# Attention stage: the value product of a block ahead of the last share of gate steps

**Profiler page.** How to read it: one execution, slowest core, us unless ns; L and a number is a source line. 1 busy time by engine, 2 the same in 40 slices (tenths; PEclk the granted TensorE clock), 3 DMA queues, 4 the chain that set the end, 5 groups by cost and what they waited for, 6 DMA issues and landing times. The chain is left out here.

```text
span 1874.5 us, 25922 instructions
## 1 busy us (share of the span) xinstructions
PE 1739.9 (93%) x10828; PEld 1615.5 (86%) x10828; DVE 720.3 (38%) x1418; ACT 599.5 (32%) x1106; POOL 411.0 (22%) x254
## 2 busy tenths in 40 slices
PE   5899995989899999978999898999999999999997
PEld 2699994778778877757999898999989999999996
DVE  2412115546667778753445463111211121112235
ACT  3322113244455656532243353201210121012311
POOL 1545532000000000000244453221222122212421
PEclk9899997799999999987999999999999999999998
DMA  9344425211110100122532222111111111111422
GB/s 294 90 102 116 120 79 159 80 51 46 41 42 27 42 23 27 50 90 74 180 96 68 66 94 57 46 46 53 49 35 45 48 54 36 45 49 54 125 68 58
DMA packets 205768, 137.14 MB, mean 73 GB/s; under 512 B 44629, under 2 KB 201473, under 8 KB 205609
## 3 DMA queue, kind: packets, MB, share of 16 engines
q1 hardware_dynamic: 195755, 123.06, 23.0%
q10 hardware_dynamic: 9894, 12.39, 2.0%
HBM read 115.82 MB, written 21.92 MB: 73 GB/s over the span
## 5 line engine op out<-in xcount | busy, mean ns | idle before, releaser
L2116 POOL TENSOR_TENSOR ff_lo<-ff_raw,ff_hi 128x1024 fp32r<-128x1024 f32 x56 | 136.9, 2447 | 490.8 <-ACT ff_hi L1932 490.8
L1235 PE MATMUL gate_ps<-h_hi,gate_w_cut 128*128 128x344 f32 x768 | 227.4, 344 | 12.1 <-ACT gate_sum L1356 9.6
L1235 PEld LDWEIGHTS gate_ps<-h_hi,gate_w_cut 128*128 128x128 f32 x768 | 141.3, 193 | 17.9 <-ACT gate_sum L1356 9.6
L2293 PE MATMUL ff_acc<-h_hi,ff_hi 128*128 128x344 f32 x672 | 142.6, 321 | 0.6 <-DVE relu_c L2442 0.6
L2293 PE MATMUL ff_acc<-h_lo,ff_hi 128*128 128x344 f32 x672 | 142.6, 320 | 0.0
L2293 PE MATMUL ff_acc<-h_hi,ff_lo 128*128 128x344 f32 x672 | 141.9, 319 | 0.0
L1329 ACT ACTIVATE prob<-scores,bias 128x640 f32<-128x640 f32 (+7 forms) x192 | 106.0, 558 | 102.7 <-DVE bias L1397 55.3
L1932 ACT ACTIVATE ff_hi<-ff_raw 128x1024 fp32r<-128x1024 f32 x56 | 58.6, 1051 | 227.8 <-DMA ff_raw<-in_w_ff_dram 227.8
L2293 PE MATMUL ff_acc<-f_hi,ff_lo 128*128 128x344 f32 x576 | 123.3, 323 | 5.6 <-issue 5.6
L1424 DVE TENSOR_TENSOR p_lo<-pT,p_hi 128x512 fp32r<-128x512 f32 (+1 forms) x148 | 101.4, 686 | 66.7 <-ACT p_hi L1340 66.2
L2293 PE MATMUL ff_acc<-f_hi,ff_hi 128*128 128x344 f32 x576 | 123.4, 323 | 2.2 <-issue 2.2
(11 more groups left out here) (376 smaller groups left out, 3939.4 us busy)
## 6 DMA issues: line engine op xcount, KB each, us to landing
ff_raw<-in_w_ff_dram SPq DMA_DIRECT2D x56, 512.0 KB, 4.1
wa_rest<-in_w_ada_dram SPq DMA_DIRECT2D x16, 1024.0 KB, 5.3
gate_spill<-gate_sum SPq DMA_DIRECT2D x48, 172.0 KB, 1.9
gates<-gate_spill SPq DMA_DIRECT2D x16, 516.0 KB, 4.9
wa<-in_w_ada_dram SPq DMA_DIRECT2D x8, 1024.0 KB, 9.9
gate_w_raw<-in_w_in_dram SPq DMA_DIRECT2D x16, 512.0 KB, 4.1
w_raw<-in_w_in_dram SPq DMA_DIRECT2D x30, 256.0 KB, 6.4
xt<-in_x_prompt_dram ACTq DMA_DIRECT2D x4, 1024.0 KB, 9.3
```

The source lines that it names most:

```text
L1235: last = pe.matmul(gps[:, 0:CH], gw_cut[:, 1 - u % 2, a, k], h[:, k, c * CH:(c + 1) * CH], start=(k == 0 and n == 0), stop=(k == KD - 1 an ...
L2116: pool.tensor_tensor(lo, raw, hi.bitcast(F32), ALU.subtract).then_inc(wflo_ready, 1)
L2293: last = pe.matmul(accs[s][:, c, 0:CH], w[:, z % SLOTS, k], x[:, k, c * CH:(c + 1) * CH], start=(k == 0 and n == 0), stop=(k == KD - 1 and ...
```

**Timings so far.**

| what | us |
|---|---|
| median of three runs | 1876.79 (1876.13 to 1878.8) |
| profiled execution, its own time | 1876.33 |
| profiled execution, span | 1874.5 |
| TensorE busy in the span | 1739.9 (93%) |
| attention stage, first to last turn | 378.0 to 823.2 |
| gate steps in the stage, busy | 215.3 + 117.6 |
| turns (592 transposes), busy | 91.2 |
| value products of full blocks, busy | 54.2 + 51.5 |

**Computes.**

```python
s_s = jnp.einsum('nthgd,nthkd->nthgk', q, kv_g[..., 0, :]) * scale
p_s = masked_softmax(s_s, s_mask[:, :, :, None, :])
o_s = jnp.einsum('nthgk,nthkd->nthgd', p_s.astype(q.dtype), kv_g[..., 1, :])
...
return gates[..., 0:1] * o_c + gates[..., 1:2] * o_s + gates[..., 2:3] * o_w
...
z = jnp.einsum('ntd,de->nte', h, w_in)   # g_merge: the last 2048 columns of z
...
m = g_a * jnp.einsum('ntc,cd->ntd', o_nsa, w_up_nsa) + g_b * jnp.einsum('ntc,cd->ntd', o_pool, w_up_pool)
```

**Patch.** In TensorE's program of the stage, the call of `values(t - 1)` stands directly behind `turn(t)`, ahead of the loop over the last share of the block's gate steps. The instructions of the other engines, their order, and all waits stay as they are.

```diff
                         turn(t)
+                        if t >= 1:
+                            values(t - 1)
                         for x in steps_after(t, len(jobs_at(t))):
                             fill(x)
-                        if t >= 1:
-                            values(t - 1)
                     values(NBL - 1)
```

**Estimate beforehand.** The prediction took TensorE as the limit in the attention stage: about 10 us of new waits, less perhaps 4 to 5 us coming back, net about 5 us slower, giving 1882 us, range 1875 to 1890.

**Effect.** Change in run time: +0.62%.

The changed kernel took 1889.8 us (median of five runs, 1884.59 to 1893.83) against 1877.42 us for the kernel before beside it: a ratio of 1.0062, 95% interval 1.0048 to 1.0075, some 12 us slower. The profiled execution took 1891.56 us with a span of 1889.8 us.

The account below looks back on a forecast made before the run.

Parts of the forecast that it names:

- to no other waiter: Attention stage, TensorE: the removed share of gate steps helps nobody else; the next turn still stands behind the same value product.
- an earlier last product would free the output bank sooner: Strongest contrary case: ties hold, output bank and gate-copy waits free sooner, about 1873 us; faster by over 0.2% given 0.13.
- a near tie of 0.1 us after one gate step: Value product reached 2.27 us after the turn began, low half done at 2.16 us, if no score product stands between.
- a wait of 0.9 us in five blocks after none: Blocks without a gate step or score product: 1.24 us stand against 2.16; five such blocks wait about 0.9 us each.
- small waits in some thirty more: Value products of some thirty more blocks wait 0.15 to 0.3 us where ScalarE or VectorE is late.
- some 10 us of new waits in all: Sum for the value products' waits on low halves: five blocks plus some thirty more, about 10 us.
- What comes back: A later TensorE finds its banks and exponentials ready: perhaps 4 to 5 of 16.5 us of those waits return.
- The predicted net of the low halves: Attention stage: new low-half waits less what comes back, about 5 us slower; slower by over 0.2% given 0.57.

**Why the direction was right and the main cause was missed.**

The kernel got slower by 12 us (1889.8 against 1877.42, ratio 1.0062). Two waits of the value products grew: one for the low halves of the probabilities, which VectorE makes for every block, and one for the output bank, which the first product after each pair of units (the opening product) needs empty. **The main cause is the output bank, not the low halves.** With only the 15 opening products moved ahead of their share of gate steps (matmuls of another projection that fill TensorE's time), the kernel lost 8 us (1886.49 against 1878.06, ratio 1.0043, interval 1.003 to 1.0056), with 10.7 us of waits for the bank and no added waits for the low halves. With all moved but those 15, it lost 3 us (1880.29, ratio 1.0016, interval 1.0002 to 1.0031). Within these intervals the two parts add up to the whole.

- **The step that failed: that the removed share of gate steps was given "to no other waiter", and that an earlier last product would free the output bank sooner, a chance to be faster.** The opening product waits on a second chain: last product of the old pair, ScalarE's copy of half the bank (0.59 us), VectorE's sum that empties it (`qT`, 0.69 us), opening product. In the old order two shares of gate steps lay between the turn ahead of the old pair's last product and the opening product, in the new order one. The last product itself did come earlier, but it was not what the bank waited for. ScalarE takes its work in program order, and at the place looked at its copy stood behind a cut (the copy of a block's high halves), an exponential (0.69 us) and a gate copy (the copy that frees the gate steps' own bank, 0.47 us): it began 1.6 us after the last product, whose end is modelled. The waits for the bank at the value products went from 1.7 us to 9.9 us. Moving that one copy ahead of the exponential and the gate copy, with TensorE's new order kept, took them from 9.9 us to 1.2 us, and the kernel took 1880.03 us (ratio 1.0007, interval 0.9998 to 1.0015).
 The Trainium skill, "PSUM — Partial Sum Buffer", section "Engine vs sequencer instructions", says that the queue of ScalarE is a strict FIFO; the trace agrees, with the copy at 535.92 us behind a gate copy at 535.43, though its input was done near 534.29.
- **The low halves: mechanism right, size too large.** The claim was a near tie of 0.1 us after one gate step, a wait of 0.9 us in five blocks after none, small waits in some thirty more, and some 10 us of new waits in all. The waits for the low halves rose by 6.3 us (4.1 to 10.4), and from 6 to 13 in number. At five blocks with neither a gate step nor a score product between two turns the new waiting came to 4.0 us, against five times 0.9 in the forecast; at one of them the product waited 1.30 us, because VectorE had a maximum of 1.09 us in front. The other 2.3 us came at four blocks, where small waits at some thirty had been forecast: the tie held nearly everywhere. With the value products behind their share again in the 66 blocks that have no score product before their turn, the waits for the low halves fell back to 3.8 us.
- **What comes back: about right in sum, partly another wait.** Expected were 4 to 5 us from the waits for gate copies and exponentials. Gate steps waited 3.2 us less for their bank (9.6 to 6.4) and, which was not forecast, 1.2 us less for their split weights (2.2 to 1.0). The exponentials gave nothing (8.6 to 8.5 us). The predicted net of the low halves was 5 us; with everything but the opening products moved, some 3 us were measured, between 0.4 and 5.8.
- **The forecast time** of 1882 us was therefore close for the term that had been seen; the 8 us above it are the chain that had been left out. That 1889.8 us still lies inside the upper bound of 1890 is luck, since no term of the sum stood for this chain.

What stays open: whether the kernel with the early copy is slower than before at all (its interval includes 1, while the stage of its profiled execution was 3.1 us longer), and what the early copy would gain in the old order.

**What to carry to other kernels.**

Filler work in an in-order engine covers every chain that is open while it runs, not only the one at the next instruction. Before moving a piece across it, list all waits of the piece, here the low half for every block and the freed bank for the first of each pair, and follow each back through the other engines' program order. An input that is ready earlier frees nothing if the engine that must take it has other work in front; here the remedy was to move that taker's instruction.

**What the runs showed of the hardware that was not expected.**

The idle time of a wait understates the stall. In the changed kernel a turn (four transposes) was followed by a value product after 0.39 us where nothing was waited for (699.85 to 700.24 us), and after 1.17 us where the low half was late (701.73 to 702.90): a stall of 0.78 us. The row of that product shows 0.57 us idle, that of its weight load 0.81:

```profile
702.90 0.19 PEld L1297 LDWEIGHTS attn_out<-p_hi,v_st 128*128 128x128 f32 x1 [0.81 <-DVE p_lo L1424]
702.90 0.49 PE L1297 MATMUL attn_out<-p_hi,v_st 128*128 128x512 f32 x1 [0.57 <-DVE p_lo L1424]
```

The transposes before it are drawn as 0.60 us long, while the next work can follow after 0.39, so some 0.2 us of each such wait is counted as busy. With 18 more waits at the value products (26 against 8) that would be about 4 us, an estimate; TensorE's busy time in the stage did rise by 4.1 us (422.07 to 426.16) with the same matmuls. With ScalarE's early copy there were 9 more waits (17 against 8), and it rose by 1.7 us (to 423.74). The Trainium skill, "Perfetto Trace Analysis", section "Tensor Engine Instruction (MATMUL, LD_WEIGHTS)" under "Per-engine timelines", has the end of a TensorE instruction as an estimate of the profiler and not an observation; the trace fits that, with ends drawn at 0.60 us where the next work starts after 0.39, though it cannot show when the work really ended.
